# All mixing slices of a streaming encoder layer spread evenly over the first 46 of 74 units of expert rows

**Trace summary.** How to read it: one execution, slowest core, us unless ns; L and a number is a source line. 1 busy time by engine, 2 the same in 40 slices (tenths; PEclk the granted TensorE clock), 3 DMA queues, 4 the chain that set the end, 5 groups by cost and what they waited for, 6 DMA issues and landing times. The chain is left out here.

```text
span 4544.9 us, 36423 instructions
## 1 busy us (share of the span) xinstructions
PE 3180.3 (70%) x11064; PEld 1992.1 (44%) x11064; DVE 3106.0 (68%) x6491; ACT 835.5 (18%) x2078; POOL 2658.0 (58%) x2349
## 2 busy tenths in 40 slices
PE   4968558896777467976874588867765577566555
PEld 3847314473454235643652265635532245344211
DVE  0142996647749976578479856585699765858876
ACT  1221112222111113121111222211111122111100
POOL 0000566646746676667456756575577766766776
PEclk7769657598888788987986699978876778887778
DMA  5415658989989899999998999999899999999999
GB/s 127 135 49 176 171 155 198 244 270 332 340 322 370 309 348 343 380 342 323 344 351 321 328 324 379 345 332 346 325 377 351 352 358 394 358 377 376 354 405 364
DMA packets 531664, 1408.39 MB, mean 310 GB/s; under 512 B 47952, under 2 KB 223568, under 8 KB 530704
## 3 DMA queue, kind: packets, MB, share of 16 engines
q0 software_dynamic: 317856, 1149.91, 70.4%
q1 hardware_dynamic: 211088, 246.98, 16.9%
q10 hardware_dynamic: 2528, 9.18, 0.6%
HBM read 1385.98 MB, written 19.92 MB: 309 GB/s over the span
## 5 line engine op out<-in xcount | busy, mean ns | idle before, releaser
L857 PE MATMUL PS<-ring,diag 128*128 128x512 f32 (+1 forms) x2304 | 1530.5, 804 | 972.0 <-DMA ring<-in_peer_v,idx 800.6
L557 POOL DMA_INDIRECT ring<-in_peer_v,idx x1152 | 1337.8, 1161 | 733.1 <-PE PS L857 406.5
L557 POOL DMA_INDIRECT ring<-in_peer_u,idx x1152 | 1301.9, 1130 | 713.9 <-DVE hid L1557 348.9
L1557 DVE CUSTOM_DVE_ANT_0 ring<-ring,xt 128x1024 f32<-128x1024 f32 (+1 forms) x1152 | 1398.5, 1221 | 421.6 <-DMA ring<-in_peer_u,idx 297.4
L857 PEld LDWEIGHTS PS<-ring,diag 128*128 128x128 f32 (+1 forms) x2304 | 494.9, 235 | 1727.7 <-issue 1508.6
L573 PE MATMUL PS<-xnT,wring 128*128 128x256 f32 (+2 forms) x3840 | 772.8, 363 | 135.3 <-DMA wring<-in_w_in 67.4
L1567 DVE SCALAR_TENSOR_TENSOR acc<-ring,wk,acc 128x1024 f32<-128x1024 f32 (+1 forms) x576 | 739.4, 1284 | 107.4 <-DMA ring<-in_peer_v,idx 89.8
L573 PEld LDWEIGHTS PS<-xnT,wring 128*128 128x128 f32 x3840 | 690.6, 202 | 253.1 <-issue 154.3
L543 POOL DMA_DIRECT2D xt<-xn_scr x9 | 5.4, 602 | 418.9 <-DMA xn_scr<-arena 418.9
L577 PE MATMUL PS<-wring,xnT 128*128 128x256 f32 (+1 forms) x864 | 196.7, 387 | 15.0 <-DMA wring<-in_w_in 15.0
L1173 ACT ACTIVATE diag<-ident,wk 128x128 f32<-128x128 f32 (+1 forms) x576 | 188.6, 384 | 56.8 <-DVE wk L1545 53.7
(11 more groups left out here) (179 smaller groups left out, 2630.4 us busy)
## 6 DMA issues: line engine op xcount, KB each, us to landing
wring<-in_w_in SPq DMA_DIRECT2D x110, 1024.0 KB, 11.5
wring<-in_peer_query SPq DMA_DIRECT2D x40, 1024.0 KB, 8.1
wring<-in_w_out SPq DMA_DIRECT2D x20, 1024.0 KB, 10.0
ring<-in_peer_u,idx POOLq DMA_INDIRECT x1152, 6.8
ring<-in_peer_v,idx POOLq DMA_INDIRECT x1152, 6.9
bias<-rel_scr SPq DMA_DIRECT2D x80, 144.0 KB, 6.0
wring<-in_w_branch_a SPq DMA_DIRECT2D x10, 1024.0 KB, 15.5
wring<-in_w_branch_b SPq DMA_DIRECT2D x10, 1024.0 KB, 11.5
```

Of the source, the lines that this page charges most:

```text
L557: pool.indirect_dma_start(ring[0:tile_rows[tn], n % R, :], None, u_tab if kind == "u" else v_tab, bass.IndirectOffsetOnAxis(ap=idx[0:tile_ ...
L857: mm = pe.matmul(PS[0:rows, 6 + half, :], diag[0:rows, seq % ND, 0:rows], ring[0:rows, n % R, 512 * half:512 * (half + 1)], start=(h == 0 ...
L1557: dve.tensor_tensor_reduce(row, row, xt[0:rows, s, :], 1.0, 0.0, ALU.mult, ALU.add, hid[0:rows, m % 2, k:k + 1]).then_inc(dve_used, 1)
```

**Starting point.**

| what | value |
|---|---|
| median of 3 runs (range) | 4526.58 us (4524.16 to 4538.19) |
| the profiled execution, its own time | 4546.75 us |
| its span in the trace | 4544.9 us |
| PE busy, share | 3180.3 us, 70% |
| DVE busy, share | 3106.0 us, 68% |
| POOL busy, share | 2658.0 us, 58% |
| ACT busy, share | 835.5 us, 18% |
| DMA moved, mean rate | 1408.39 MB, 310 GB/s |
| gathers of rows, queue q0, share of 16 engines | 1149.91 MB, 70.4% |
| weights and the rest, queue q1, share | 246.98 MB, 16.9% |
| first gather issued | about 428 us |

**Reference program.**

```python
z = rmsnorm(x, norm_mix) @ w_in            # q,k,v | f,i,q,gate | gate_a, gate_b
o_a = band_attention(q_a, k_a, v_a, rel_bias)   # chunks of 64, own + 8 before
o_b = hgrn2(q_b, k_b, v_b, logf)           # gated linear recurrence, chunk by chunk
merged = sigmoid(gate_a) * (o_a @ w_a) + sigmoid(gate_b) * (o_b @ w_b)
h = x + merged @ w_out
xt = rmsnorm(h, norm_ffn)
# PEER: 8 heads, 16 experts of 16,384 for each token and head
s = einsum('nhpd,phkd->nhpk', (xt @ w_query).reshape(n, 8, 2, 128), sub_keys)
idx, gate = top16_of_product_keys(s)
hid = gelu(einsum('nd,nhkd->nhk', xt, u_tab[idx]))
y = h + einsum('nhk,nhkd->nd', gate * hid, v_tab[idx])
return rmsnorm(y, norm_final)              # and the new k, v and states
```

**Modification.**

`interleave` no longer works group by group. It makes one list of all slices that are left after group 0's first head, in their old order, and steps through it evenly by cost over the items of the first 46 units. The remaining 28 units have no slices between their items. Every slice and every item stays as it was.

```diff
+MIXED = 46
...
-    m = 0
-    for g in range(NG):
-        costs = [(steps, c) for c in slices(g)[0][slices(g)[1]:]]
-        if g + 1 < NG:
-            steps = mix(g + 1)
-            costs += [(steps, c) for c in slices(g + 1)[0][:slices(g + 1)[1]]]
-        last = m + len(GROUPS[g]) * PH
-        items = [it for now in work[m:last] for it in now]
-        total = sum(c for _, c in costs) * (1 if g + 1 < NG else 2.5)
-        spent = at = 0
-        for n, it in enumerate(items):
-            while at < len(costs) and spent <= total * n / len(items):
-                next(costs[at][0])
-                spent += costs[at][1]
-                at += 1
-            unit(*it[:3])
-        while at < len(costs):
+    costs = [(steps, c) for c in slices(0)[0][slices(0)[1]:]]
+    for g in range(1, NG):
+        steps = mix(g)
+        costs += [(steps, c) for c in slices(g)[0]]
+    items = [it for now in work for it in now]
+    over = sum(len(now) for now in work[:MIXED])
+    total = sum(c for _, c in costs)
+    spent = at = 0
+    for n, it in enumerate(items):
+        while at < len(costs) and spent <= total * n / over:
             next(costs[at][0])
+            spent += costs[at][1]
             at += 1
-        m = last
-    for _ in steps:
-        raise AssertionError("slices are left")
-    for now in work[m:]:
-        for it in now:
-            unit(*it[:3])
+        unit(*it[:3])
+    assert at == len(costs)
```

**Forecast.** Rows were taken to bound the kernel: GpSimd's 2,304 gathers, with DMA engines nearly full. 290 us saved and 290 us given back cancel; 32 us of filled idle time off 4527 gives 4495 us, range 4390 to 4630.

**Effect.** Run time went up by 4.6%.

The kernel after takes 4744.44 us (median of 8 runs, 4728.92 to 4753.32) against 4536.98 us for the kernel before beside it: a ratio of 1.046, with a 95% interval of 1.0439 to 1.0481. It is slower by about 207 us. The profiled execution has a span of 4723.5 us, 178.6 us more than the 4544.9 us of before. The execution profiled after was a short one of its kernel (4725.23 us), the one before a long one (4546.75 us); what follows accounts for their 179 us, not for the other 29.

A forecast was written before the change was run, and what follows sets the result against it.

The forecast's parts named there:

- What rows alone give: Last units: rows alone take 43.2 us per unit of 32 gathers; 21 more such units save 290 us.
- What the packed units cost: The 46 mixed units: with every slice keeping its price, each pays 6.3 us more, giving the 290 us back.
- idle time filled: The 46 mixed units: packing fills some idle time, 0.7 us per unit, 32 us off 4527.
- The side that the prediction named as the strongest against it: Dense units: rows wait behind slices, each unit 3 us above proportion, giving 4660 us; slower in all 0.39.
- Two of its premises: Dense units, for the slower side: TensorE and VectorE both near full, and the ring of ten empties.
- the choice of experts: Whole kernel: no choice of experts comes too late for its unit.
- Room on the DMA engines: Matrix stretches: the DMA share is 0.95 and has a little room.
- 59 us of TensorE per dense unit: Dense units: TensorE work wanted, 29 x 1.37 + 19 us, against 68 us if the excess of 18 us grows in proportion.

**Why the prediction was wrong.**

It forecast 4495 us, faster; the kernel became 4.6% slower, to 4744 us. With more slices between the rows of a unit (one tile and head, 32 gathers), VectorE and TensorE freed the buffers of gathered rows later, and GpSimd waited 353 us more for them.

**What rows alone give: right in the sum.** The prediction read 43 us per unit of rows alone, from GpSimd's back-to-back gathers, and 290 us saved by 21 more such units. Units 48 to 63 take 42.2 us each after. The first gather of unit 46, the 737th from `u_tab`, before and then after (start, length in us):

```profile
3094.00 0.93 POOL L557 DMA_INDIRECT ring<-in_peer_u,idx  x1 [0.31 <-issue]
```

```profile
3557.87 0.94 POOL L548 DMA_INDIRECT ring<-in_peer_u,idx  x1 [1.10 <-DVE hid L1548]
```

So the last 28 units shrank from 1451 to 1166 us: 285 us. That the sum came so close is partly luck. It priced all units alike at 57 us before, where units 46 and 47 took 81 us each and units 48 to 63 took 54.5.

**What the packed units cost: this step failed.** The prediction let every slice keep its price, so that 46 units would give back 6.3 us each, 290 us, and then took 0.7 us each off for idle time filled, a size that no row gave. Up to unit 46 the kernel after lost 464 us (3558 less 3094), 10.1 us per unit: 3.8 us above proportion instead of 0.7 below it. That is 174 us more than in proportion; the 464 us lost less the 285 saved are the 179 us between the two spans. The side that the prediction named as the strongest against it, dense units 3 us above proportion because rows wait behind slices, was the right kind and a little small. Two of its premises did not hold: TensorE and VectorE were not near full (busy 51 and 48 of 69.4 us per unit), and the ring of buffers was not empty more often but full: VectorE's waits for rows fell from 3.4 to 2.5 us per unit.

**The main cause is the wait for slots of the ring of ten rows.** GpSimd's waits for VectorE and TensorE to free a slot rose from 763.5 to 1116.9 us over the execution, when a price in proportion would have left the sum as it was. Per unit they are 0.1 us beside rows alone, 12.4 us in the mixed units of before (16 to 47) and 24.3 us in those of after (16 to 45): 37% more slice cost per unit (28 to 38, by the program's own figures), twice the wait. Spread over 60 units instead of 46, with 29 of slice cost per unit, the same global order waits 13.4 us per unit in units 16 to 31 and the kernel takes 4572 us. So density, not the new order, makes most of the loss. TensorE's clock does not: it was granted 0.83 in these units before and 0.85 after. Nor does the choice of experts, for which GpSimd waited 53.0 us before and 14.8 us after, as the prediction had it.

**Room on the DMA engines was no argument.** The prediction set the DMA share of 0.95 beside a little room that packing would fill. The share fell to 0.89 when packed. With seven eighths of the weight bytes left out it fell to 0.77 in units 16 to 31, and the unit still took 68.6 us instead of 69.2. A high share there went along with the gathers; it was not the limit. Transfers counted in places: without those bytes units 32 to 45 of the kernel after took 65.1 us instead of 69.4, and units 48 to 63 of the kernel before, with a share of 0.99, 49.9 instead of 54.5. But with the bytes left out of both kernels the loss up to unit 46 was still 445 of 464 us.

**Busy time was added up where waiting counts.** The prediction wanted 59 us of TensorE per dense unit against 68 us in proportion and took the difference for idle time to be filled. TensorE was in fact busy 54.2 us per unit in units 16 to 31 after (867.91 of 1107 us), but the unit took 69.2 us. With half of the projections' matmuls left out, TensorE had 10.2 us less to do and the unit shrank by 3.9 us, though part of the rest went into new waits for weights. With half of the rows' arithmetic left out, the waits for slots stayed at 380 us over these 16 units (385 with all of it), and left out of both kernels it brought the loss up to unit 46 from 464 to 428 us only. No engine's busy time alone makes the dense unit long. What the trace shows growing is the engines' waiting for each other inside the slices. VectorE's waits in units 16 to 47 before and then in units 16 to 45 after, the longest in sum (line, releaser: us in total, times, longest us; `mark_a` is ScalarE's sign that a stage has ended):

```profile
DVE ring L1557 <- DMA ring<-in_peer_u,idx: 84.5, 71, 3.4
DVE arena L1245 <- PE PS L573: 51.0, 12, 11.4
...
DVE ring L1557 <- ACT mark_a L868: 31.8, 6, 13.0
```

```profile
DVE arena L1236 <- PE PS L564: 76.9, 20, 13.2
DVE ring L1548 <- ACT mark_a L859: 67.3, 8, 25.6
...
DVE T L1353 <- ACT T L1032: 51.8, 3, 19.2
DVE ring L1548 <- DMA ring<-in_peer_u,idx: 50.2, 36, 5.7
```

Before, VectorE's longest sum was for rows, the resource it should wait for. After, it stands for TensorE's products and for ScalarE at the end of a stage, up to 25.6 us at a time, while ten gathered rows cover some 13 us of gathers (ten at the 1.32 us that one takes beside rows alone). All its listed waits but those for rows went from 11.6 to 18.2 us per unit, 57% more where the slice cost rose by 37%; its busy time went from 43.3 to 48.0 us. Its waits for rows are the pauses that more slices could fill. They were 11.4 us per unit beside rows alone but only 3.4 us in the mixed units of before, so on VectorE most of the room that the prediction counted on was already spent. A reading that fits the runs, but is not shown by one of them: with fewer row items between two slices, an engine comes to the next slice before the other has handed over, stands there in order, and the rows queued behind it keep their slots. No run took the handovers away by themselves, so how the extra wait divides between them and the slices' own work stays open.

**The stretch bought was not idle capacity.** Beside rows alone VectorE waits 182 us for rows in 16 units, yet 416 more VectorE instructions there (175 us at 0.42 us) cost 173 us, against 75 us in the dense units, because each gather on GpSimd became 0.2 us longer.

**What to carry to other kernels.**

Where engines run two streams in one fixed order, try the slices of the second spread as far along the first as the order allows; here 46, 60 and about 67 units took 4744, 4572 and 4537 us (the last in another order). A price per slice read at one density need not hold at a higher one, and here the wait for ring slots showed it where no busy share did. A high DMA share beside a mixed stretch may only echo the gathers; look at which wait ends last on the engine that issues them. Before packing, ask how long one engine can stand in a slice compared with what the ring of buffers covers.

**What the runs showed of the hardware.**

Beside rows alone, a gather on GpSimd takes longer when VectorE runs more two-input instructions: 1.01 us as the kernel stands, 1.21 us with one product of 128 x 256 more per row of `u_tab`, 1.20 us with a scalar-tensor-tensor. The added 0.42 us of VectorE came back as 2 x 0.21 us of GpSimd. In dense units a gather took 1.01 us instead of 1.15 with half of the rows' arithmetic left out; but there the added products did not lengthen it (1.10 us against 1.15), so more VectorE work does not slow the gathers everywhere.

The Trainium skill, "SBUF — State Buffer", section "SBUF: two separate sides", says that VectorE and GpSimd share one pair of ports by an exclusive lock. VectorE takes it in a two-port mode, or with two SBUF inputs against a GpSimd operation that reads SBUF; and GpSimd, locked out by a two-port operation, cannot write descriptors. The added instructions had two SBUF inputs; which of a gather's steps they held up, no run shows. A lock over every two-input instruction and every whole gather does not fit: in units 48 to 63 of the kernel after, VectorE's 484 us and the gathers' 517 us lie within 676 us, so they overlap in good part. In units 16 to 45 of the kernel after, the 132 gathers beside which VectorE ran nothing took 0.94 us each; of the 335 that VectorE's work covered from end to end half took 0.95 us or less, though their mean was 1.29 us.
